# Two-layer decoder trunk, first attention unit: evictions placed behind the next tile's norm, projections issued in halves

## The chip, the cores and the metric

The kernel runs as one program on all 8 cores of one Trainium2 chip. Each core has its own share of the work and no core waits for another within the program. The metric is the device time of the slowest core in microseconds, as a median over runs. Profiles show one execution, on its slowest core (core 7 here), with times counted from the start of its span.

## The reference

The reference is one inference step of a two-layer trunk with 4 prompts of 4096 tokens and 128 single-token samples, width 1024. Layer 0 has the attention, which is what this case is about:

```python
h = rms_norm(x, g_mix[i]) * (1 + sc1) + sh1          # norm, then adaLN scale and shift
qkv = (h @ w_qkv).reshape(batch, n_tok, N_GROUPS, 3, HEADS_PER_GROUP, HEAD_DIM)
for g, (window, dilation) in enumerate(((128, 1), (512, 4), (2048, 16))):
    o, lse = dilated_attn_prompt(q, k, v, bias_g, window, dilation)
# ... outputs of the three groups mixed by softmax(lse), then @ w_o, gated residual
# ... then SwiGLU FFN; layer 1: convolution module and FFN; final RMSNorm
```

Each core takes one half of one prompt's queries (2048 tokens, with the 2048 tokens before them as keys), 16 samples, and all heads. `sc1` and `sh1` come from a small product of the conditioning vector with `w_mod`.

## The kernel before

**Stages.** Layer 0's attention is worked in 24 units, each one head slot of one window group, in the order of `UNITS`. For every unit the kernel projects q, k and v for all tokens out of `hT` (the normed input, kept in SBUF), then does scores, exponentials and values bank by bank. Projections of the next unit are interleaved with the attention of the present one. The output projection, both FFNs and the convolution follow.

**The norm runs once, ahead of and beside unit 0.** The 4096 tokens come in 16 tiles of 256 (`TILES`, line 145: tokens of tiles 5 to 15 first, then 4 to 0). In this text tile i is the i-th in that order. The steps of a tile are:

- load: SP loads 1 MB into a staging buffer (`load_tile`, line 2129). Buffers are reused as `STAGE` (line 146) says; the load of the next tile in a buffer is issued at the `af` step of the tile that holds it, once both engines are done with that.
- `sq` i: ScalarE squares the tile into `sq[i % 2]` (line 1186).
- `rs` i: TensorE sums the squares over the partitions with eight matmuls against ones (line 761, "square sum"), ScalarE takes logarithm and exponential to get the factor (lines 1177 and 1179), and VectorE scales the tile by it (line 1538).
- `af` i: ScalarE applies scale and shift to 2 of the 8 chunks (line 1196), VectorE to 6 (line 1547), both into `hT`.
- `own`: the same for the 16 sample columns: VectorE squares them (line 1528), TensorE sums (line 761), ScalarE takes the factor, VectorE scales and applies the affine (lines 1534, 1552, 1554).

**Projections of unit 0** are groups of matmuls, each into one PSUM bank: q0 to q4 (line 779), k0 to k5 (line 794), v0 to v5 (line 828), s0 for the samples (line 806). Groups p of q and k with 512 columns need two tiles. ScalarE empties q (line 1218), v (line 1246, and line 1244 for what is also an output) and s; VectorE empties k (line 1575, and line 1571 for what is also an output).

**What sets the order.** One list, `ORDER`, is walked by all five engines; each does its own part of every step, in order, and waits by semaphores. For unit 0 the list comes from `first_order` (line 175), which puts each group into the iteration behind the one that brings its last tile. What it yields, one line per iteration i (which has `sq` i+3, `rs` i+2, `af` i):

```text
i=1: sq4 rs3 af1 k0            i=6: sq9 rs8 af6
i=2: sq5 rs4 af2 own           i=7: sq10 rs9 af7 q2 k3 v2
i=3: sq6 rs5 af3 q0 k1 v0      i=8: sq11 rs10 af8
i=4: sq7 rs6 af4               i=9: sq12 rs11 af9 q3 k4 v3
i=5: sq8 rs7 af5 q1 k2 v1      i=10: sq13 rs12 af10 q4 k5 v4 s0 v5
```

Tiles 11 to 15 are normed among the steps of unit 0's attention (`S` scores, `V` values) and unit 1's projections (`second_groups`, line 192).

**Banks.** Modulation products, square sums and all projection groups share four PSUM banks, taken in turn (`mm = Banks(psum, [0, 1, 2, 3], ...)`, line 668). `take` (line 90) hands out the next of the four, and `clear` (line 104) gives the waits on whoever emptied it last:

```python
def take(self, key):
    b = self.numbers[self.i % len(self.numbers)]
    self.i += 1
```

**The first scores** need the unit's bias table `Eb`, which SP loads at its step `s0`/`load_bias` (line 2144), behind the store of v4's output rows on its queue.

Of the kernel before, what the change touches and what calls it, by code (L numbers as in the profile page):

```python
# [49 lines left out]
def pieces(t0, t1, step=512):  # L50
    out = []
    t = t0
    while t < t1:
        n = min(step, t1 - t)
        out.append((t, n))
        t += n
    return out
# [117 lines left out]
def first_order(groups, q_pieces, k_pieces):  # L175


    last = {}
    for x in groups:
        if x[0] in ("q", "k"):  # L180
            last[x] = tiles_ready(*(q_pieces if x[0] == "q" else k_pieces)[x[2]])
        elif x[0] == "v" and x[2] < 5:
            last[x] = tiles_ready(1536 + 512 * x[2], 512)
    out = [("sq", 0), ("sq", 1), ("mod", 0), ("rs", 0), ("mod", 1), ("sq", 2), ("rs", 1), ("mod", 2), ("mod", 3), ("cols", 0)]
    for i in range(11):
        out += [("sq", i + 3), ("rs", i + 2), ("af", i)] + [("own",)] * (i == 2)
        if i > 0:
            out += [x for x in groups if last.get(x) == i - 1]
    return out + [x for x in groups if last.get(x) == 10] + [x for x in groups if x not in last]


def second_groups(groups):
# [161 lines left out]
def emit(known):  # L354
# [73 lines left out]
    sq = [lo.alloc("sq0", [128, KC, 256], BF16)]  # L428
# [153 lines left out]
    ORDER = first_order(UNIT_GROUPS[0], Q_PIECES, K_PIECES[units[0][1]])  # L582
    for u in range(24):
# [4 lines left out]
        k = len(steps_u) // 5  # L588
        for i in range(5):
            ORDER += (mods[i - 2:i - 1] if 2 <= i < 4 else []) + steps_u[i * k:(i + 1) * k if i < 4 else len(steps_u)]  # L590
        if u == 11:
            ORDER += [("cols", idx) for idx in range(1, 4)]
    ORDER += [("V", 23, 8), ("xv", JOBS - 1), ("F", 7, 4), ("M", 7, 3), ("M", 7, 4)]
    CHUNKS = pieces(0, 2080)
    NORM_ARGS = {"n1": (0, 0, 0), "f0": (1, 0, 24), "m1": (2, 1, 0), "f1": (3, 1, 24)}
    HALVES = ((0, 1), (2, 3))
# [13 lines left out]
    for x, s, h in ((("gu", 0, 0, 2), "m1", 0), (("p1", 0, 0), "m1", 1), (("gu", 1, 0, 2), "fin", 0)):  # L610
        i = GATE_I[x]
# [47 lines left out]
    with contextlib.ExitStack() as st:  # L659
# [80 lines left out]
        def tensor_program(pe):  # L740
# [146 lines left out]
            def denominators(slot, c):  # L887
                n = CHUNKS[c][1]
                ps = mm.take(("den", slot, c))
# [29 lines left out]
            for step in ORDER:  # L919
                if step[0] == "xs":  # L920
                    job_scores(step[1])
                elif step[0] == "xv":
                    job_values(step[1])
                elif step[0] == "mod":
                    mod_tile(step[1])
                elif step[0] == "rs":
                    square_sum(step[1], 256)
                elif step[0] == "own":
                    square_sum(16, NS)
                elif step[0] == "q":  # L930
                    project_q(step[1], step[2])
                elif step[0] == "k":
                    project_k(step[1], step[2])
                elif step[0] == "s":
                    project_samples(step[1])
                elif step[0] == "v":
                    project_v(step[1], step[2])
                elif step[0] == "S":
                    scores(step[1], step[2])
                elif step[0] == "V":  # L940
                    values(step[1], step[2])
                elif step[0] == "F":
                    denominators(step[1], step[2])
# [215 lines left out]
        def scalar_program(act):  # L1159
# [139 lines left out]
                act.wait_ge(*nd.full.at(("xv", n)))  # L1299
                act.activation(num[:, g * 8 + slot, b:b + 4], nd.of(("xv", n))[:, 0:4], AF.Copy).then_inc(*nd.act.tick(("xv", n)))  # L1300

            for step in ORDER:
                if step[0] == "xs":
                    job_exp(step[1])
                elif step[0] == "xv":
                    job_keep(step[1])
                elif step[0] == "mod":
                    mod_tile(step[1])
                elif step[0] == "sq":
                    squares(step[1])  # L1310
                elif step[0] == "rs":
                    rstd_of(step[1], 256)
                elif step[0] == "af":
                    affine(step[1])
                elif step[0] == "own":
                    rstd_of(16, NS)
                elif step[0] == "q":
                    store_q(step[1], step[2])
                elif step[0] == "s":
                    store_samples(step[1])  # L1320
                elif step[0] == "v":
                    store_v(step[1], step[2])
                elif step[0] == "S":
                    if step[1] == 0 and step[2] == 0:
                        for w in tile_done(10):
                            act.wait_ge(*w)
                        exp_bias(0)
                    exp_scores(step[1], step[2])
                    if step[2] == 2 and step[1] + 1 < len(units):
                        exp_bias(step[1] + 1)  # L1330
                elif step[0] == "V" and step[1] % 3 == 0:
                    first_group(step[1], step[2])
                elif step[0] == "F":
                    reciprocal(step[1], step[2])
# [178 lines left out]
        def vector_program(dve):  # L1513
# [12 lines left out]
            def own_squares():  # L1526
                dve.wait_ge(*xs_ld.at("xs"))
                dve.tensor_tensor(sq_own[:], xs_sb[:], xs_sb[:], ALU.mult).then_inc(*own_sq.tick("sq"))

            def scale_tokens(i):  # L1530
                dve.wait_ge(*rstd_done.at(i))
                if i == 16:
                    dve.wait_ge(*own_sq.at("sq"))
                    dve.tensor_tensor(xs_sb[:], xs_sb[:], rstd_own[:].unsqueeze(1).broadcast_to([128, KC, NS]), ALU.mult).then_inc(*own_sq.tick("mul"))
                    return
                dve.wait_ge(*sq_done.at(i))
                for k0, k1, x in stage_parts(i):
                    ins = dve.tensor_tensor(x[:], x[:], rstd1[i % 2][:].unsqueeze(1).broadcast_to([128, k1 - k0, 256]), ALU.mult)
                ins.then_inc(*mul_dve.tick(i))
# [87 lines left out]
                dve.tensor_tensor(dst, acc[:, c0:c0 + n], psm[:, c0:c0 + n],  # L1627
                                  ALU.mult).then_inc(*ot_done.tick((slot, c)))

            for step in ORDER:  # L1630
                if step[0] == "rs":
                    scale_tokens(step[1])
                elif step[0] == "af":
                    affine(step[1])
                elif step[0] == "own":
                    own_squares()
                    scale_tokens(16)
                    sample_affine()
                elif step[0] == "cols":
                    dve.wait_ge(*mm.act.at(("mod",) + MODS[3 if step[1] == 0 else 23]))  # L1640
                    scale_columns(step[1])
                elif step[0] == "k":
                    store_k(step[1], step[2])
                elif step[0] == "S":
                    weigh(step[1], step[2])
                elif step[0] == "V" and step[1] % 3 > 0:
                    add_group(step[1], step[2])
                elif step[0] == "M":
                    divide(step[1], step[2])
# [779 lines left out]
```

## Time and profile before

| | |
|---|---|
| median of 3 runs | 2421.82 us (2419.24 to 2424.88) |
| profiled execution | 2423.05 us |
| its span, core 7 (slowest) | 2421.5 us (cores 2400.6 to 2421.5) |
| mean granted TensorE clock of the cores | 0.965 to 0.970 of full speed |
| TensorE matmuls busy | 2183.8 us, 90% of the span |
| VectorE, ScalarE, GpSimd busy | 888.0, 935.8, 666.5 us |
| chain that ended last | PE 76%, DMA 7%, issue 5%, DVE 4%, ACT 4% |

In the rows, PE is TensorE's matmuls, PEld its weight loads, DVE is VectorE, ACT ScalarE, POOL GpSimd, and SP the engine that issues most loads (SPq is its queue). L779 is line 779 of the kernel before. `ps_b` is a PSUM bank. A timeline row gives start and length of an instruction, or of several alike in a row, and in brackets how long the engine stood idle before it and what released it. Instructions of one engine overlap a little, so the distance of two starts is often shorter than the length shown. PEclk is the granted clock as a share of full speed, averaged over a stretch; the clock itself has two levels, 1.2 and 2.4 GHz.

### The profile page before, as it was taken

The page shows a single profiled execution, that of the slowest core. Times are in us where ns is not written, and L with a number is a line of the kernel's source. Part 1 is how long each engine was busy: PE and PEld are TensorE (multiplying, and loading weights), DVE is VectorE, ACT ScalarE, POOL GpSimd, SP SyncE. Part 2 cuts the span into 40 slices and gives each one's busy share as a digit, 9 for nine tenths or more (in the row PEclk, how much of TensorE's full clock was granted, in tenths as well). Part 3 has the DMA queues.
Part 4 walks back from the last instruction along what each step waited for, and adds up shares of the span by engine and source line. Part 5 has one row for each costly group of instructions (what it writes and reads, how often), then busy time and mean ns, then how long its engine had stood idle before and what let it go on. Part 6 is the DMA issues. An engine that isn't in the chain of part 4 may idle for free.

```text
span 2421.5 us, 50053 instructions; the slowest of 8 cores (2400.6 to 2421.5 us)
## 1 busy us (share of the span) xinstructions
PE 2183.8 (90%) x18299; PEld 1267.4 (52%) x18299; DVE 888.0 (37%) x1493; ACT 935.8 (39%) x1945; POOL 666.5 (28%) x934
## 2 busy tenths in 40 slices
PE   1568999999999999868999999989779899999996
PEld 1336666767767776634444444446436344444443
DVE  1643433333443444444221222136437522112222
ACT  2543444444445444426221233136457523121211
POOL 2004555655343444510111211121143011121102
PEclk9889999999999999879999999999989899999998
DMA  9625788887445445571665256356595157627824
GB/s 183 178 62 94 136 130 142 131 155 121 88 89 93 91 75 100 97 143 41 82 94 83 43 76 88 57 86 122 89 153 100 39 70 94 88 42 103 125 55 107
DMA packets 281740, 238.88 MB, mean 99 GB/s; under 512 B 51488, under 2 KB 252704, under 8 KB 281504
## 3 DMA queue, kind: packets, MB, share of 16 engines
q0 software_dynamic: 191968, 151.39, 45.7%
q1 hardware_dynamic: 89536, 84.30, 11.8%
q8 instruction: 155, 2.54, 0.4%
q14 instruction: 81, 0.66, 0.1%
HBM read 345.45 MB, written 41.54 MB: 160 GB/s over the span
## 4 chain that ended last, share of the span: by engine, by line
PE 76%; DMA 7%; issue 5%; DVE 4%; ACT 4%; SPq 2%; POOL 2%; DVEq 0%; ACTq 0%; POOLq 0%
PE ps_b L1011 25%; PE ps_b L1034 13%; PE ps_b L828 9%; PE ps_b L794 8%; PE ps_b L779 6%; PE ps_b L1058 3%; PE ps_b L1078 2%; PE ps_b L876 2%; PE ps_b L850 1%; DMA x_mod<-xT 1%; DMA wst<-w_mod 1%; SPq L2132 1%; DMA Vx<-cv 1%; DMA koutT<-kst 1%; DMA Kx<-ckT 1%
## 5 line engine op out<-in xcount | busy, mean ns | idle before, releaser
L1011 PE MATMUL ps_b<-hF,wg 128*128 128x512 bf16 x1408 | 332.5, 379 | 1.9 <-ACT hF L1390 1.8
L1011 PE MATMUL ps_b<-hF,wu 128*128 128x512 bf16 x1408 | 332.6, 379 | 0.0
L1034 PE MATMUL ps_b<-aT,wd 128*128 128x512 bf16 x1408 | 306.9, 379 | 0.0
L1734 DVE TENSOR_TENSOR aT<-gsb,ps_b 128x512 bf16<-128x512 f32 x176 | 120.8, 687 | 454.3 <-PE ps_b L1011 426.5
L828 PE MATMUL ps_b<-wq,hT 128*128 128x128 bf16 x4416 | 285.2, 223 | 0.7 <-DVE KT L1575 0.7
L794 PE MATMUL ps_b<-hT,wq 128*128 128x512 bf16 (+2 forms) x1216 | 272.8, 369 | 10.7 <-DMA wq<-wqkv 5.4
L828 PEld LDWEIGHTS ps_b<-wq,hT 128*128 128x128 bf16 x4416 | 269.5, 126 | 2.3 <-issue 0.8
L1595 DVE TENSOR_TENSOR Pb<-Pf,Eb 128x512 bf16<-128x512 f32 x192 | 135.6, 706 | 362.9 <-ACT Pf L1258 273.4
L1408 ACT ACTIVATE gsb<-ps_b 128x512 f32<-128x512 f32 x176 | 105.0, 597 | 373.0 <-PE ps_b L1011 372.9
L1011 PEld LDWEIGHTS ps_b<-hF,wu 128*128 128x128 bf16 x1408 | 137.8, 98 | 166.1
L1034 PEld LDWEIGHTS ps_b<-aT,wd 128*128 128x128 bf16 x1408 | 136.4, 98 | 162.2
L2044 POOL DMA_DIRECT2D wg<-w_gate x44 | 38.9, 885 | 659.0 <-PE ps_b L1011 388.5
L779 PE MATMUL ps_b<-hT,wq 128*128 128x512 bf16 (+1 forms) x960 | 197.2, 350 | 23.6 <-DVE hT L1547 19.8
L1011 PEld LDWEIGHTS ps_b<-hF,wg 128*128 128x128 bf16 x1408 | 134.0, 98 | 158.1 <-issue 3.0
L1353 ACT ACTIVATE sqr<-xr 128x512 bf16<-128x512 f32 x120 | 73.4, 626 | 292.9 <-DVE xr L1686 172.0
L1686 DVE SCALAR_TENSOR_TENSOR xr<-ps_b,modT,xr 128x512 f32<-128x512 f32 x96 | 71.6, 749 | 274.5 <-PE ps_b L1034 260.1
L794 PEld LDWEIGHTS ps_b<-hT,wq 128*128 128x128 bf16 x1216 | 108.6, 99 | 117.7 <-issue 24.2
L1995 POOL TENSOR_TENSOR psm<-psm,Pb 128x256 f32<-128x256 f32 x128 | 94.4, 738 | 237.1 <-DVE Pb L1595 236.9
L1258 ACT ACTIVATE Pf<-ps_b 128x512 f32<-128x512 f32 (+1 forms) x216 | 119.0, 551 | 90.3 <-PE ps_b L850 79.0
L779 PEld LDWEIGHTS ps_b<-hT,wq 128*128 128x128 bf16 x960 | 78.2, 99 | 100.9 <-issue 34.6
L1246 ACT ACTIVATE Vb<-ps_b 128x512 bf16<-128x512 f32 x144 | 82.9, 577 | 111.1 <-PE ps_b L828 109.7
L1575 DVE CAST KT<-ps_b 128x512 bf16<-128x512 f32 x144 | 95.6, 665 | 55.0 <-PE ps_b L794 54.7
(243 smaller groups left out, 2894.5 us busy)
## 6 DMA issues: line engine op xcount, KB each, us to landing
wst<-w_mod POOLq DMA_DIRECT2D x96, 256.0 KB, 7.1
wg<-w_gate POOLq DMA_DIRECT2D x44, 512.0 KB, 7.6
wu<-w_up POOLq DMA_DIRECT2D x44, 512.0 KB, 10.0
wd<-w_down POOLq DMA_DIRECT2D x32, 704.0 KB, 6.4
wq<-wqkv POOLq DMA_DIRECT2D x24, 768.0 KB, 10.2
Kx<-ckT POOLq DMA_DIRECT2D x96, 128.0 KB, 4.4
Vx<-cv POOLq DMA_DIRECT2D x96, 128.0 KB, 4.8
koutT<-kst SPq DMA_DIRECT2D x40, 256.0 KB, 3.0
```

Source lines behind the costliest of these rows:

```text
L779: ins = pe.matmul(ps[:, :n], wq[b][:, k, 0:128], hT[:, k, t0:t0 + n], start=(k == 0), stop=(k == KC - 1))
L794: ins = pe.matmul(ps[:, :n], wq[b][:, k, 128:256], hT[:, k, t0:t0 + n], start=(k == 0), stop=(k == KC - 1))
L828: ins = pe.matmul(ps[:, qi * 128:(qi + 1) * 128], hT[:, k, tlo:tlo + 127 * r + 1:r], wq[b][:, k, 256:384], start=(k == 0), stop=(k == KC - 1))
L1011: ins = pe.matmul(ps[:], wt[:, k, j % 2 * 128:j % 2 * 128 + 128], hcols(hF, p)[:, k, :], start=(k == 0), stop=(k == KC - 1))
L1034: ins = pe.matmul(ps[:], wd[q % 2][:, j, :], aT[:, j, p % 2 * 512:p % 2 * 512 + 512], start=(j == 0), stop=(j == NJ - 1))
L1246: ins = act.activation(Vb[u % 2][:, i * 4:i * 4 + ng, :], ps, AF.Copy)
L1258: ins = act.activation(Pf[bi % 2][:, :cols], sc.of((u, j))[:, :cols], AF.Exp)
L1408: act.activation(t[:], mm.of(key)[:], AF.Silu).then_inc(*mm.act.tick(key))
L1575: dve.tensor_copy(by_residue(KT[u % 2], r)[:, :, t0 // r:(t0 + n) // r], ps[:, :n].rearrange("p (m res) -> p res m", res=r)).then_inc(*mm. ...
L1595: dve.tensor_tensor(pb[:].rearrange("p (s e q) -> p s e q", s=2, e=2), pf[:].rearrange("p (s e q) -> p s e q", s=2, e=2), band, ALU.mult). ...
L1734: dve.tensor_tensor(aT[:, j, p % 2 * 512:p % 2 * 512 + 512], gsb[GATE_I[step] % 2][:], mm.of(("up", l, j, p))[:], ALU.mult).then_inc(*mm.d ...
L1995: pool.tensor_tensor(tok, tok, parts[0], ALU.add).then_inc(*half_sum.tick((u, j)))
```

## The change

Three things are edited.

1. `first_order` no longer issues all groups that have become ready behind `af` at once. They go onto a list `ready`, and from iteration 3 on the first half of it is issued in each iteration.
2. The sample column norm, one step `own` before, is three steps in iterations 2, 3 and 4: squares on VectorE; sum and factor on TensorE and ScalarE; scaling and affine on VectorE.
3. ScalarE and VectorE walk a second list, `DRAINS`, made from `ORDER` by `behind_tiles`: steps q, k, v and s are held back, steps `sq`, `rs`, `af` and `own` pass them, and what is held is put out behind the next `af`, or ahead of any other step. TensorE, GpSimd and SP still walk `ORDER`.

```diff
@@ first_order
     out = [("sq", 0), ("sq", 1), ("mod", 0), ("rs", 0), ("mod", 1), ("sq", 2), ("rs", 1), ("mod", 2), ("mod", 3), ("cols", 0)]
+    ready = []
     for i in range(11):
-        out += [("sq", i + 3), ("rs", i + 2), ("af", i)] + [("own",)] * (i == 2)
-        if i > 0:
-            out += [x for x in groups if last.get(x) == i - 1]
-    return out + [x for x in groups if last.get(x) == 10] + [x for x in groups if x not in last]
+        out += [("sq", i + 3), ("rs", i + 2), ("af", i)] + [("own", i - 2)] * (2 <= i < 5)
+        ready += [x for x in groups if last.get(x) == i - 1]
+        if i >= 3:
+            n = (len(ready) + 1) // 2
+            out, ready = out + ready[:n], ready[n:]
+    return out + ready + [x for x in groups if last.get(x) == 10] + [x for x in groups if x not in last]
+
+
+def behind_tiles(order):
+    out, held = [], []
+    for x in order:
+        if x[0] in ("q", "k", "v", "s"):
+            held.append(x)
+        elif x[0] in ("sq", "rs", "af", "own"):
+            out.append(x)
+            if x[0] == "af":
+                out, held = out + held, []
+        else:
+            out, held = out + held + [x], []
+    return out + held
@@ emit
+    DRAINS = behind_tiles(ORDER)
@@ tensor_program and scalar_program
-                elif step[0] == "own":
+                elif step == ("own", 1):
@@ scalar_program and vector_program
-            for step in ORDER:
+            for step in DRAINS:
@@ vector_program
-                elif step[0] == "own":
+                elif step == ("own", 0):
                     own_squares()
+                elif step == ("own", 2):
                     scale_tokens(16)
                     sample_affine()
```

The list that TensorE walks from iteration 1 on is then the following, with the order of ScalarE and VectorE under it. k steps are VectorE's evictions, q, v and s steps ScalarE's.

```text
ORDER    i=1: sq4 rs3 af1                 i=6: sq9 rs8 af6 k2
         i=2: sq5 rs4 af2 own0            i=7: sq10 rs9 af7 v1 q2
         i=3: sq6 rs5 af3 own1 k0 q0      i=8: sq11 rs10 af8 k3
         i=4: sq7 rs6 af4 own2 k1         i=9: sq12 rs11 af9 v2 q3
         i=5: sq8 rs7 af5 v0 q1           i=10: sq13 rs12 af10 k4 v3 q4 k5 v4 s0 v5

DRAINS   i=3: sq6 rs5 af3 own1            i=7: sq10 rs9 af7 k2
         i=4: sq7 rs6 af4 k0 q0 own2      i=8: sq11 rs10 af8 v1 q2
         i=5: sq8 rs7 af5 k1              i=9: sq12 rs11 af9 k3
         i=6: sq9 rs8 af6 v0 q1           i=10: sq13 rs12 af10 v2 q3 k4 v3 q4 k5 v4 s0 v5
```

Further on, in unit 1, the evictions of q0, q2 and q3 of that unit change places with a norm step beside them; everything else stays.

## Rows read from the trace of the kernel before

**Rows 1.** The page: its span, and TensorE's busy tenths in 40 slices.

```profile
span 2421.5 us, 50053 instructions; the slowest of 8 cores (2400.6 to 2421.5 us)
...
PE   1568999999999999868999999989779899999996
```

**Rows 2.** Windows of 20 us: busy time of each engine, granted clock, DMA.

```profile
core 7: us, PE busy (x) PEld busy (x) DVE busy (x) ACT busy (x) POOL busy (x), PEclk, DMA share, GB/s
...
80.00:100.00 20.00, 12.14 (x85) 6.98 (x82) 11.92 (x24) 11.72 (x18) 0.54 (x1) 0.83 0.62 155
...
120.00:140.00 20.00, 12.96 (x70) 6.25 (x69) 8.23 (x15) 5.35 (x8) 0.00 (x0) 0.71 0.00 1
...
180.00:200.00 20.00, 19.28 (x246) 15.45 (x245) 9.71 (x21) 9.28 (x22) 2.77 (x4) 1.00 0.25 76
```

**Rows 3.** TensorE's waits, 0 to 260 us: total, times, longest.

```profile
PE ps_b L761 <- ACT sq L1186: 27.6, 10, 6.7
PE ps_b L779 <- DVE hT L1547: 19.8, 4, 7.0
PE ps_b L761 <- DVE sq_own L1528: 7.8, 1, 7.8
```

**Rows 4.** Timeline of ScalarE in one round of the loop.

```profile
96.59 0.60 ACT L1246 ACTIVATE Vb<-ps_b 128x512 bf16<-128x512 f32 x1 [4.08 <-PE ps_b L828]
97.08 1.90 ACT L1186 ACTIVATE sq<-x_psm 128x2048 bf16<-128x2048 f32 x1
98.88 0.47 ACT L1177 ACTIVATE rstd<-ps_b,epsc 128x256 f32<-128x256 f32 x1
...
100.75 1.89 ACT L1186 ACTIVATE sq<-x_edge 128x2048 bf16<-128x2048 f32 x1
```

**Rows 5.** Timeline of VectorE: sample squares, tile scales, one affine, one k eviction.

```profile
73.62 0.28 DVE L1528 TENSOR_TENSOR sq_own<-xs_sb 128x128 bf16<-128x128 f32 x1
...
77.96 2.29 DVE L1538 TENSOR_TENSOR x_value<-x_value,rstd 128x2048 f32<-128x2048 f32 x1 [1.23 <-ACT rstd L1179]
...
88.02 2.35 DVE L1538 TENSOR_TENSOR xlow<-xlow,rstd 128x1024 f32<-128x1024 f32 x2
...
94.81 0.69 DVE L1575 CAST KT<-ps_b 128x512 bf16<-128x512 f32 x1 [2.50 <-PE ps_b L794]
100.03 2.29 DVE L1538 TENSOR_TENSOR x_acc<-x_acc,rstd 128x2048 f32<-128x2048 f32 x1 [4.52 <-ACT rstd L1179]
102.24 2.02 DVE L1547 TENSOR_SCALAR hT<-x_key,Acol,modT 128x256 bf16<-128x256 f32 x6
104.17 2.28 DVE L1538 TENSOR_TENSOR x_psm<-x_psm,rstd 128x2048 f32<-128x2048 f32 x1
...
130.93 2.29 DVE L1538 TENSOR_TENSOR x_mod<-x_mod,rstd 128x2048 f32<-128x2048 f32 x1 [4.52 <-ACT rstd L1179]
```

**Rows 6.** Timeline of TensorE: square sums, the sample sum, q, k and v groups.

```profile
51.82 1.87 PE L761 MATMUL ps_b<-sq,ones_b 128*128 128x256 bf16 x8 [2.05 <-ACT sq L1186]
...
74.04 0.36 PE L761 MATMUL ps_b<-sq_own,ones_b 128*128 128x16 bf16 x8 [7.84 <-DVE sq_own L1528]
...
99.13 1.03 PE L761 MATMUL ps_b<-sq,ones_b 128*128 128x256 bf16 x8 [1.76 <-ACT sq L1186]
104.40 3.49 PE L779 MATMUL ps_b<-hT,wq 128*128 128x512 bf16 x8 [4.24 <-DVE hT L1547]
...
138.54 1.89 PE L794 MATMUL ps_b<-hT,wq 128*128 128x512 bf16 x8
140.27 1.95 PE L828 MATMUL ps_b<-wq,hT 128*128 128x128 bf16 x32
```

**Rows 7.** SP's queue: the issue of tile 6, and its time to landing.

```profile
49.88 9.09 SPq L2132 DMA_DIRECT2D x_key<-xT  x1
...
DMA to landing us min/median/max: 18.6/18.6/18.6
```

**Rows 8.** The chain that ended last: the bias table and the last tile.

```profile
143.68 4.88 DMA Eb<-ebias
...
157.09 6.45 DMA x_mod<-xT
```

More of the change, by code:

```diff
@@ L1314, in scalar_program @@
                     affine(step[1])
-                elif step[0] == "own":
+                elif step == ("own", 1):
                     rstd_of(16, NS)
@@ L1628, in divide @@
                                   ALU.mult).then_inc(*ot_done.tick((slot, c)))
-            for step in ORDER:
+            for step in DRAINS:
                 if step[0] == "rs":
@@ L1634, in vector_program @@
                     affine(step[1])
-                elif step[0] == "own":
+                elif step == ("own", 0):
                     own_squares()
+                elif step == ("own", 2):
                     scale_tokens(16)
```

## The prediction, made before the changed kernel ran

> **What bounds the kernel now.** I read the page first. TensorE is busy 90% of the span, and the forty slices of 60.5 us show where it is not: the first four read 1, 5, 6 and 8, and of the rest two read 6, two 7 and all others 8 or 9 [rows 1]. This change acts within the first four, so there is idle time to win. The edited order reaches from tile 5 to the last tile, about 60 to 180 us. The windows give the shape of that stretch: from 80 to 100 and from 120 to 140 us TensorE is busy 12.1 and 13.0 of 20 us, at a mean granted clock of 0.83 and 0.71, and VectorE (11.9 and 8.2 us) and ScalarE (11.7 and 5.4 us) are not full either, while the DMA engines fall from a share of 0.62 to 0.00 [rows 2]. By 180 us TensorE is full at a clock of 1.00 [rows 2]. No engine is at its limit between 80 and 140 us, so the time there is a chain of waits.
>
> The waits name it: TensorE stood 27.6 us for ScalarE's squares, 19.8 us for VectorE's affine output and 7.8 us once for the sample squares [rows 3]. The timelines then show one loop, run once per two tiles. TensorE ends q, k and v of a pair; ScalarE empties the v bank at 96.59, only then squares the next tile at 97.08, takes the factor from 98.88 [rows 4]; VectorE scales at 100.03, applies the affine at 102.24 [rows 5]; only then can TensorE start the next q at 104.40, 4.24 us idle [rows 6]. The groups of TensorE and the norm of the next tiles hardly overlap. VectorE's scales of tiles 7, 9 and 12 at 88.02, 104.17 and 130.93 put two tiles 16.15 us apart and the next three 26.76 us [rows 5]: some 8.6 us per tile.
>
> **The part removed: groups and evictions in the way of the norm.** In the new order TensorE gets at most two groups between two square sums, and an eviction stands behind the next tile's square, factor and affine on ScalarE and VectorE. No instruction is added or lost. The loop becomes a recurrence, and I work it out with the durations of before.
>
> What limits it is the ring of four PSUM banks. Every square sum and every group takes the next bank, and waits until what held it four takes earlier is emptied. In the new order these takes run: sum 6, k1, sum 7, v0, q1, sum 8, k2, sum 9, v1, q2, sum 10, k3, sum 11, v2, q3, sum 12, with k0 and q0 ahead. So sums 7, 8, 10, and 12 take the banks of k0, k1, k2, k3, which VectorE now empties only behind its affine; sums 9 and 11 take those of v0 and v1, which ScalarE empties behind its affine. These are the waits that the change adds. Behind a sum on TensorE stand the next groups, and behind the factor stands VectorE's whole chain.
>
> *A step that waits for a k bank*, from the start of one factor's logarithm to the next: 1.15 us to VectorE's scale (98.88 to 100.03 [rows 4, 5]), scale 2.21 (100.03 to 102.24), affine 1.93 (102.24 to 104.17), k eviction 0.69 [rows 5], 0.14 to TensorE's start (the sample squares end at 73.90, their sum starts at 74.04), square sum 1.03 [rows 5, 6], and 0.1 to ScalarE, an estimate by that same hand-over: 7.25 us. A sum took 1.87 where the clock was low (51.82) [rows 6]; with that the step is 8.09.
>
> *A step that waits for a v bank*: logarithm, exponential and affine 1.87 (98.88 to 100.75), v and q evictions 0.49 each (96.59 to 97.08), square 1.80 (97.08 to 98.88) [rows 4]: 4.65 us, with the sum hidden beside the square. TensorE has k2 or k3 to run first; at the lower clock that is 3.49 us, as for the q at 104.40, and 1.87 for the sum: about 5.4 us. VectorE needs 4.14 us there and waits a little.
>
> So a pair costs 11.9 us (13.5 with the dearer terms) where it cost 16.15.
>
> **The start.** Sample squares, sum and scaling come apart. Before, sum 5 stood on TensorE behind the sample sum, which waited 7.84 us for VectorE's squares at 73.62, behind affine 2 [rows 5, 6]. Now sum 5 goes ahead. ScalarE's square 6 follows affine 2 at about 69.6 (tile 6 was issued at 49.88 and landed 18.6 us later, at 68.5 [rows 7]), and VectorE scales tile 5 right behind affine 2 and the sample squares, at 73.6 in place of 77.96 [rows 5]. Tile 6: VectorE is free at 77.7; ScalarE waits for the sample sum until 74.3, takes some 0.5 for it and 2.0 for square 7, then 1.15: 77.9. (The 0.5 and 2.0 are estimates, by 0.88 for a full factor and 1.9 for a square in one piece.) Tile 7: affine 4 and k0 end at 82.2 on VectorE, sum 7 starts on an idle TensorE at 82.35, I take 1.87, and its logarithm starts at 84.3, the scale at 85.45 (before 88.02). The sample scaling, three short instructions with waits between, an estimated 1.5 us on VectorE by the 0.28 of the sample squares, lies in that wait and costs nothing; without the cover it would cost its 1.5.
>
> **The sum.** Logarithm 7 at 84.3; plus 7.25, 4.65, 7.25, 4.65, 7.25 for 8 to 12: 115.35. Scale 12 at 116.5 (before 130.93), affine 10 ends at 120.7. k4 and v3 fill TensorE meanwhile (1.89 and 1.95). Then q4, k5, v4: 1.73, 1.73 (138.54 to 140.27) and 1.95 end at 126.3, where v4 ended at 142.2 (140.27 and 1.95) [rows 6]: 15.9 us gained, the top. The bottom has the dearer terms: three sums at 1.87 (2.5 us), two v-bank steps at 5.4 (1.5), q4 at 3.49 (some 1.5), 5.5 us in all: 10.4 us gained. The rows lie at both levels: a sum behind 1.76 us idle took 1.03, one behind 2.05 us idle in a thin stretch 1.87; q behind 4.24 us idle took 3.49 [rows 6]. The new idle times before sums 8, 10, 12 (2 us or less at 8, 2 to 3 at the others) lie between, so I take the middle, **13.2 us**. Up to 2 us more are lost if v3 ends late.
>
> Behind v4 nothing shortens or absorbs it: the bias table is issued on SP behind v4's store and lands 4.88 us later, and the first exponential waits for it; the last tile's load waits for affine 11 at 157.09 and the chain stands 6.45 us on it [rows 8]. Both move along. In unit 1, three q evictions change places with a norm step on ScalarE (0.49 each at most); I cost them at nothing, since that 6.45 us load wait covers the first and no bank is due behind the others, and at 0.5 us each without cover. Loads on SP: tiles 11 and 12 are asked for after affines 3 and 4, at about 77.8 and 82.1, and are needed at 98 and 106; a tile lands in 6.45 us on a free queue [rows 8] and 18.6 on a full one [rows 7], and between 80 and 140 us the DMA engines have room [rows 2]. POOL's load of the second unit's weights, behind affine 5, goes out some us earlier and isn't needed before 127. On SP and POOL nothing else stands behind a moved step.
>
> The profiled execution took 2423.05 us (span 2421.5), 1.23 over the median of 2421.82. Less 13.2: 2409.9 for such an execution, and **2408.6 us** as a median. Its own range is 2404 to 2414, by the two ends and the spread of the runs.
>
> **Rivals.**
> 1. *The ring doesn't bind.* Then VectorE's work sets the pace from scale 6: six times 4.14, plus k evictions of 0.18 and three of 0.6, plus 1.5 for the samples: scale 12 at 106.2, 24.7 us gained, 2397 us. For it: TensorE would have only about 25 us of work there (six sums of 1.03, ten groups of 1.9). Against it: four banks in the code, and the takes counted above. 7 in 100.
> 2. *TensorE stays at its lower clock level (1.2 GHz) through the stretch.* Granted 0.71 to 0.83 with a third of its time idle [rows 2] means part of it was there. Then a k-bank step is v and q, at 3.9 (twice 1.95, an estimate) and 3.49, plus the sum 1.97: 9.4 us; a v-bank step 5.5; logarithm 8 at 93.7, 12 at 123.5; k4, v3, q4, k5, v4 end at 141.9, against 142.2. No change: 2421.5 us, 8 in 100. Against it: the v group at 140.27 took 1.95, and TensorE is busier now.
> 3. *The same level lasts into the attention of unit 0*, and the kernel is slower. Place: 180 to 200 us of before, where TensorE is busy 19.28 us at 1.00 [rows 2]. Run at half, it adds up to 19 us: 2440 us. It decides from 5 us of such work at half speed beyond the stretch. Against it: that stretch starts alike in both. 5 in 100.
> 4. *Part of the gain is lost*: a v3 that ends late, or transfers of several cores that meet: 5 to 8 us gained, 2414 to 2417. 12 in 100.
>
> The rows show sums at 1.03 behind idle gaps of 1.76 us [rows 6], so short gaps left the clock up. The Trainium skill, "TensorE: Matmul & The Clock Gate", section "A second HAM failure mode: psum-queue depth-cycling", says that cycling through banks with small idle times between groups makes the clock oscillate between its two levels and loses throughput. That speaks against shorter bursts of groups; by it the bottom of the sum (10.4 us gained, 2411.4 us) or rival 2 would hold.
>
> **How the numbers follow.** The forecast has 68 in 100. About 0.2% (4.8 us) is what a measurement of this kernel can tell from no change. Faster by more: forecast, rival 1 and rival 4, 0.87; within: rival 2, 0.08; slower: rival 3, 0.05. The range for 8 in 10 joins forecast and rival 4: 2403 to 2417.
>
> **What would show it.** Scales 5, 6, 7 near 73.6, 77.9, 85.5; scales from there 7.3 and 4.7 us apart in turn; VectorE idle about 3 us before scales 8, 10 and 12, with TensorE's sums waiting for a k eviction; TensorE never waiting for the sample squares; v4 ending near 129 in place of 142.2; the bias table landing 13 us earlier; from there an equal distance. Equal steps of 4 to 5 us show rival 1; sums of 1.87 and v groups over 3 us show rival 2. I am wrong if TensorE fills the stretch, or if a later load takes the time back.

## The result, and the profile after

The changed kernel took 2408.57 us as a median of 16 runs, the kernel before, run beside it, 2424.53. The ratio is 0.9935 with a 95% interval of 0.9916 to 0.9955, so by 2424.53 it is 15.8 us faster (10.9 to 20.4). The forecast was 2408.6 us, or 13.2 us faster than the 2421.8 known then. That the time agrees to less than 0.1 us is luck: the kernel before came out 2.7 us slower in these runs than was known, and the gain 2.6 us larger than forecast, and the two cancel. Single runs far above these, from a slower state of the chip, are left out of the ratios.

The profiled execution took 2409.42 us; its longest core is core 2, where the rows shown before are of core 7. Lines of `kernel.py` have moved by 20 or so: L781 is the square sum, L799, L814 and L848 are q, k and v, L1558 is VectorE's scale, L1595 its k eviction, L1197 the logarithm of the factor.

The page of the kernel after, answering to [rows 1]:

```profile
span 2407.9 us, 49824 instructions; the slowest of 8 cores (2380.2 to 2407.9 us)
...
PE   1578998999999999779999999989779799999996
```

The third slice (121 to 182 us) went from 6 to 7; slices are too coarse for more, so the windows come next. Windows of the same kernel, core 2, answer to [rows 2]; the third, 15 us earlier, stands for the 180 to 200 us of the kernel before:

```profile
80.00:100.00 20.00, 14.27 (x110) 10.12 (x112) 14.37 (x29) 11.89 (x17) 0.54 (x1) 0.83 0.69 164
100.00:120.00 20.00, 12.58 (x96) 7.82 (x97) 13.44 (x23) 11.04 (x18) 0.00 (x0) 0.91 0.34 98
...
165.00:185.00 20.00, 19.82 (x242) 15.50 (x243) 10.46 (x23) 10.08 (x22) 2.78 (x4) 1.00 0.31 81
```

The kernel before, core 7, had in the second of these stretches:

```profile
100.00:120.00 20.00, 9.76 (x68) 5.43 (x67) 14.11 (x23) 12.71 (x19) 0.00 (x0) 0.78 0.36 106
```

From 80 to 100 us TensorE is busy 14.3 us where it was 12.1, and VectorE 14.4 where it was 11.9; from 100 to 120 us TensorE is busy 12.6 us where it was 9.8. The waits of TensorE from 0 to 260 us answer to [rows 3]:

```profile
PE ps_b L781 <- ACT sq L1206: 33.5, 7, 7.9
PE ps_b L781 <- DVE KT L1595: 8.3, 3, 3.6
PE ps_b L781 <- DVE KT L1593: 3.6, 1, 3.6
PE ps_b L781 <- DVE sq_own L1548: 3.6, 1, 3.6
...
PE ps_b L781 <- ACT QT L1238: 2.8, 1, 2.8
PE ps_b L781 <- ACT Vb L1266: 2.2, 2, 1.1
```

The 19.8 us that q groups waited for the affine output are gone. In their place stand waits that the kernel before didn't have: square sums waiting for a k eviction (L1595 three times, 8.3 us, and L1593, the small k0, once, 3.6 us) and for a v eviction (2.2 us). Those are the ring of banks. The sample sum still waits 3.6 us for its squares, where it was 7.8. TensorE's timeline around the sums of tiles 7 to 10 and 12, which answers to [rows 6]:

```profile
81.71 1.86 PE L781 MATMUL ps_b<-sq,ones_b 128*128 128x256 bf16 x8 [3.64 <-DVE KT L1593]
83.37 3.62 PE L848 MATMUL ps_b<-wq,hT 128*128 128x128 bf16 x32
...
90.03 1.03 PE L781 MATMUL ps_b<-sq,ones_b 128*128 128x256 bf16 x8 [1.25 <-DVE KT L1595]
90.90 1.89 PE L814 MATMUL ps_b<-hT,wq 128*128 128x512 bf16 x8
93.91 1.03 PE L781 MATMUL ps_b<-sq,ones_b 128*128 128x256 bf16 x8 [1.12 <-ACT Vb L1266]
...
102.23 1.03 PE L781 MATMUL ps_b<-sq,ones_b 128*128 128x256 bf16 x8 [3.60 <-DVE KT L1595]
...
114.28 1.86 PE L781 MATMUL ps_b<-sq,ones_b 128*128 128x256 bf16 x8 [3.44 <-DVE KT L1595]
```

VectorE's scales of tiles 5 to 12 in the same kernel answer to [rows 5]:

```profile
72.78 2.29 DVE L1558 TENSOR_TENSOR x_value<-x_value,rstd 128x2048 f32<-128x2048 f32 x1
77.12 2.29 DVE L1558 TENSOR_TENSOR x_key<-x_key,rstd 128x2048 f32<-128x2048 f32 x1
84.88 2.36 DVE L1558 TENSOR_TENSOR xlow<-xlow,rstd 128x1024 f32<-128x1024 f32 x2 [2.43 <-ACT rstd L1199]
92.37 2.29 DVE L1558 TENSOR_TENSOR x_acc<-x_acc,rstd 128x2048 f32<-128x2048 f32 x1 [2.59 <-ACT rstd L1199]
97.00 2.29 DVE L1558 TENSOR_TENSOR x_psm<-x_psm,rstd 128x2048 f32<-128x2048 f32 x1 [0.39 <-ACT rstd L1199]
104.57 2.29 DVE L1558 TENSOR_TENSOR x_edge<-x_edge,rstd 128x2048 f32<-128x2048 f32 x1 [2.74 <-ACT rstd L1199]
...
109.20 2.29 DVE L1558 TENSOR_TENSOR x_mod<-x_mod,rstd 128x2048 f32<-128x2048 f32 x1 [0.39 <-ACT rstd L1199]
...
117.45 2.29 DVE L1558 TENSOR_TENSOR x_mod<-x_mod,rstd 128x2048 f32<-128x2048 f32 x1 [3.42 <-ACT rstd L1199]
```

The forecast had scales at 73.6, 77.9 and 85.5, then steps of 7.25 and 4.65 us in turn. Here they are 7.49 (84.88 to 92.37), 4.63, 7.57, 4.63 and 8.25, and VectorE stands idle 2.4 to 3.4 us before each scale whose sum waited for a k bank, and 0.39 before scales 9 and 11, whose sums waited for a v bank.

One core's start depends on when its first tiles land, so all further comparisons are means over the 8 cores of a profiled execution. Four moments serve: the start of scale 5, of scale 12, of the first scores on TensorE (S0), and of GpSimd's halo copy that ends unit 0 (end 0), each read from the timelines of the eight cores.

| kernel | scale 5 | scale 12 | scale 5 to 12 | S0 | end 0 | ratio to before (95%) |
|---|---|---|---|---|---|---|
| before | 77.67 | 130.60 | 52.93 | 143.52 | 200.48 | 1 |
| after | 72.81 | 117.77 | 44.96 | 128.62 | 185.53 | 0.9935 (0.9916 to 0.9955) |

S0 comes 14.90 us earlier and end 0 14.95: what was won ahead of S0 is kept through unit 0. Over the whole span the mean of the cores falls from 2412.0 to 2395.4 us, 16.6 us, so behind unit 0 nothing is given back either. The steps between scales 7 and 12, as means over the eight cores, are 7.49, 4.63, 8.06, 4.63 and 7.93.

### The profile page after: what moved, and what is told of

It is laid out like the page before. It is cut to its first block, busy times and chain, and to the rows that moved or that the text cites. A ratio compares the mean times of both kernels' runs of the same rounds, so it can differ in the third digit from the quotient of the medians.

```text
span 2407.9 us, 49824 instructions; the slowest of 8 cores (2380.2 to 2407.9 us)
## 1 busy us (share of the span) xinstructions
PE 2165.7 (90%) x18070; PEld 1268.0 (53%) x18299; DVE 890.7 (37%) x1493; ACT 934.6 (39%) x1945; POOL 664.3 (28%) x934
## 4 chain that ended last, share of the span: by engine, by line
PE 76%; DMA 7%; issue 5%; ACT 4%; DVE 4%; SPq 2%; POOL 2%; DVEq 0%; ACTq 0%; POOLq 0%
PE ps_b L1031 25%; PE ps_b L1054 13%; PE ps_b L848 10%; PE ps_b L814 8%; PE ps_b L799 6%; PE ps_b L1078 3%; PE ps_b L1098 2%; PE ps_b L870 2%; PE ps_b L896 2%; SPq L2153 1%; DMA Vx<-cv 1%; DMA koutT<-kst 1%; DMA Kx<-ckT 1%; ACT hF L1410 1%; PE ps_b L1130 1%
## 5 line engine op out<-in xcount | busy, mean ns | idle before, releaser
L848 PE MATMUL ps_b<-wq,hT 128*128 128x128 bf16 x4416 | 286.9, 223 | 0.5 <-ACT Vb L1266 0.4
L814 PE MATMUL ps_b<-hT,wq 128*128 128x512 bf16 (+2 forms) x1176 | 264.8, 367 | 9.2 <-DVE KT L1595 5.3
L848 PEld LDWEIGHTS ps_b<-wq,hT 128*128 128x128 bf16 x4416 | 271.0, 126 | 1.7 <-issue 0.9
L799 PE MATMUL ps_b<-hT,wq 128*128 128x512 bf16 (+1 forms) x924 | 184.2, 339 | 6.8 <-DVE KT L1595 3.1
L814 PEld LDWEIGHTS ps_b<-hT,wq 128*128 128x128 bf16 x1216 | 108.4, 99 | 110.6 <-issue 16.3
L799 PEld LDWEIGHTS ps_b<-hT,wq 128*128 128x128 bf16 x960 | 76.5, 97 | 76.1 <-issue 6.2
L1595 DVE CAST KT<-ps_b 128x512 bf16<-128x512 f32 x144 | 95.8, 666 | 49.2 <-PE ps_b L814 48.8
## 6 DMA issues: line engine op xcount, KB each, us to landing
wq<-wqkv POOLq DMA_DIRECT2D x24, 768.0 KB, 10.4
```

What stands on the lines that cost most here:

```text
L799: ins = pe.matmul(ps[:, :n], wq[b][:, k, 0:128], hT[:, k, t0:t0 + n], start=(k == 0), stop=(k == KC - 1))
L814: ins = pe.matmul(ps[:, :n], wq[b][:, k, 128:256], hT[:, k, t0:t0 + n], start=(k == 0), stop=(k == KC - 1))
L848: ins = pe.matmul(ps[:, qi * 128:(qi + 1) * 128], hT[:, k, tlo:tlo + 127 * r + 1:r], wq[b][:, k, 256:384], start=(k == 0), stop=(k == KC - 1))
L1595: dve.tensor_copy(by_residue(KT[u % 2], r)[:, :, t0 // r:(t0 + n) // r], ps[:, :n].rearrange("p (m res) -> p res m", res=r)).then_inc(*mm. ...
```

## The experiments

All ratios are against runs of the kernel before on the same chip. The moments are of one profiled execution each, and not all of them ran on the same chip; gains in microseconds are taken from the ratio, by 2424.53. Each edit is on the changed kernel if nothing else is said.

### Groups in halves alone: evictions back in the common order

```diff
-            for step in DRAINS:     # scalar_program, vector_program
+            for step in ORDER:
```

> The groups issued in halves and the sample norm in three parts are kept; the evictions stand again in the one order of all engines, behind their groups. Theory (the ring of four banks sets the pace of the changed kernel, because k and v banks are emptied only behind the next affine): with the evictions early no square sum waits for a bank; a step is either 3.7 us (ScalarE's square, factor, affine) to 4.8 us (VectorE) or 6.1 us (sum, v, q, their evictions, square), 7.9 with a cold q. Scale 12 comes 5 to 8 us earlier than in the changed kernel on the same core; 15.7 us + 5 to 8 us gained on the kernel before, about 2403 us against 2424. Rival (placing the evictions behind the norm is what gains): without it most of the gain goes, under 6 us gained, 2418 us or more, and ScalarE waits for a v eviction before every second square, as before.

Measured: ratio 0.9900 (0.9871 to 0.9929). Scale 5 at 73.73, scale 12 at 108.59, 34.86 us behind it, S0 at 121.04. By the moments this is 7.6 us ahead of the changed kernel at S0; by time it is 24.2 us gained against 15.8, with intervals that overlap a little. Scale 12 comes 9.2 us earlier than in the changed kernel, a little more than the 5 to 8 expected. The part of the change that the title puts first, the evictions behind the norm, takes time away from it. TensorE's waits between 75 and 115 us, core 4, for the run without it:

```profile
PE ps_b L798 <- DVE hT L1566: 9.3, 3, 3.9
PE ps_b L813 <- issue: 0.2, 1, 0.2
```

No sum waits for a bank; q groups wait for the affine output, as before the change, 3 times here. VectorE in core 0 of this run:

```profile
83.88 2.35 DVE L1557 TENSOR_TENSOR xlow<-xlow,rstd 128x1024 f32<-128x1024 f32 x2
...
88.08 2.29 DVE L1557 TENSOR_TENSOR x_acc<-x_acc,rstd 128x2048 f32<-128x2048 f32 x1
...
92.82 2.28 DVE L1557 TENSOR_TENSOR x_psm<-x_psm,rstd 128x2048 f32<-128x2048 f32 x1
...
99.53 2.29 DVE L1557 TENSOR_TENSOR x_edge<-x_edge,rstd 128x2048 f32<-128x2048 f32 x1 [2.48 <-ACT rstd L1198]
```

Steps of 4.20 and 4.74 us are VectorE's own work; only the 6.71 us step has idle time, where ScalarE waits for q2 before its next square, and the factor stands behind that square. Core 0 is the dearest here: over the eight cores that step is 5.42 us as a mean. The rival, that most of the gain would go, falls.

### Evictions alone: q, k and v issued together as before, sample norm in one step

```diff
-        out += [("sq", i + 3), ("rs", i + 2), ("af", i)] + [("own", i - 2)] * (2 <= i < 5)
-        ready += [x for x in groups if last.get(x) == i - 1]
-        ...
+        out += [("sq", i + 3), ("rs", i + 2), ("af", i)] + [("own",)] * (i == 2)
+        if i > 0:
+            out += [x for x in groups if last.get(x) == i - 1]
```

> Only the order of ScalarE and VectorE is changed (evictions behind the next tile's square, factor and affine); TensorE issues q, k and v together as before, sample norm in one step. Theory (ring): a pair saves 1.2 us of v eviction and square before the factor, and loses some 0.7 us because k's bank is emptied behind the affine; 1 to 3 us gained in all, no measurable change, about 2422 us. Rival (the evictions are what gains): 10 us or more gained, 2414 us or less.

Measured: ratio 0.9983 (0.9957 to 1.0010), not told apart from no change. S0 at 140.91, 2.6 us ahead of before, within the 1 to 3 us of the ring theory and far from the rival's 10. Moving the evictions without thinning the groups only trades one wait for another: TensorE, core 0, 75 to 145 us, has square sums waiting for a q eviction and q groups for a k eviction:

```profile
PE ps_b L778 <- ACT QT L1235: 8.1, 3, 2.8
PE ps_b L796 <- DVE hT L1564: 5.7, 1, 5.7
PE ps_b L796 <- DVE KT L1592: 3.6, 2, 1.8
```

### Sample norm back in one step, and sample norm alone

```diff
-        ... + [("own", i - 2)] * (2 <= i < 5)
+        ... + [("own",)] * (i == 2)
```

> The changed kernel with the sample norm back in one step behind affine 2. Theory: square sum 5 waits again for the sample squares, scale 5 comes some 4.3 us later and every step behind it with it, so 4 us of the gain go: 11 to 12 us gained on the kernel before, about 2413 us. Rival (the start doesn't matter, the ring's waits swallow it): same time as the changed kernel, 2408 to 2409 us.

Measured: ratio 0.9963 (0.9936 to 0.9990), S0 at 133.03 against 128.62: 4.4 us back of the changed kernel, where 4.3 was expected. From scale 5 to scale 12 it takes 44.75 us against 44.96, so the loop is the same and the delay is all in its start. The ratio itself doesn't tell it from the changed kernel; the moments do.

The other way round, the kernel before with nothing but the sample norm in three parts:

```diff
-        ... + [("own",)] * (i == 2)
+        ... + [("own", i - 2)] * (2 <= i < 5)
```

> The kernel before with only the sample norm in three parts. Theory: sum 5 runs early, but q0, k1 and v0 still stand between it and square 7 and hold it: about 1 to 1.5 us gained, no measurable change. Rival (sample norm is worth its 4.3 us by itself): 4 us or more gained.

Measured: ratio 1.0009 (0.9987 to 1.0031), S0 at 143.43 against 143.52: nothing, not even the 1 to 1.5 us expected. Scale 5 came at 73.85, 3.8 us early, and scale 12 at the old place. ScalarE's v0 eviction shows where it went: core 0 of this run, then core 0 of the kernel before.

```profile
69.70 1.91 ACT L1202 ACTIVATE sq<-x_key 128x2048 bf16<-128x2048 f32 x1 [0.38 <-DMA x_key<-xT]
79.30 0.60 ACT L1262 ACTIVATE Vb<-ps_b 128x512 bf16<-128x512 f32 x1 [5.02 <-PE ps_b L844]
```

```profile
74.03 1.91 ACT L1186 ACTIVATE sq<-x_key 128x2048 bf16<-128x2048 f32 x1
79.29 0.60 ACT L1246 ACTIVATE Vb<-ps_b 128x512 bf16<-128x512 f32 x1 [1.41 <-PE ps_b L828]
```

Square 6 moved up by 4.3 us, and the v0 eviction, ahead of square 7, stayed at 79.3; ScalarE waits 5.02 us for it in place of 1.41. So the 4.4 us of the sample norm exist only once the groups are thinned: the parts of this change don't add, and taking one away says more than trying it alone.

### Eight banks instead of four ahead of the first scores

This measures the disputed cost by itself. The four banks of scores and values are idle until S0, so the ring may use them, and hands them over there.

```diff
-        mm = Banks(psum, [0, 1, 2, 3], steps("mm_full"), ...)
+        mm = Banks(psum, list(range(8)), steps("mm_full"), ...)
@@ tensor_program
                 elif step[0] == "S":
+                    if step[1:] == (0, 0):
+                        for b in range(4, 8):
+                            for w in mm.drained(mm.holds[b]):
+                                pe.wait_ge(*w)
+                        mm.numbers = [0, 1, 2, 3]
                     scores(step[1], step[2])
```

> The changed kernel with a ring of eight PSUM banks in place of four for all work ahead of the first scores (then four again). Theory (the ring sets the pace): no square sum waits for a bank, VectorE runs on without idle time, scale 12 comes 32 us behind scale 5 in place of 44.7, so 12 to 13 us less than the changed kernel: about 2396 us against 2424 of before. Rival (something else spaces the steps, such as ScalarE's order or the clock): same time as the changed kernel within 3 us.

Measured: ratio 0.9904 (0.9872 to 0.9935). Scale 12 comes 32.90 us behind scale 5, against 44.96 with four banks: 12.1 us, as expected. S0 is at 118.40, 10.2 us ahead of the changed kernel, though scale 5 came 1.0 us later in this run. The ratio alone does not tell it from the changed kernel (0.9916 to 0.9955). VectorE, core 4:

```profile
81.12 2.35 DVE L1563 TENSOR_TENSOR xlow<-xlow,rstd 128x1024 f32<-128x1024 f32 x2
...
85.92 2.28 DVE L1563 TENSOR_TENSOR x_acc<-x_acc,rstd 128x2048 f32<-128x2048 f32 x1
...
90.06 2.29 DVE L1563 TENSOR_TENSOR x_psm<-x_psm,rstd 128x2048 f32<-128x2048 f32 x1
...
94.79 2.30 DVE L1563 TENSOR_TENSOR x_edge<-x_edge,rstd 128x2048 f32<-128x2048 f32 x1
```

No idle time is left in front of any: VectorE's own work, 4.14 to 4.80 us per tile, sets the pace here. That settles the cause of the 7.5 us steps. It also is rival 1 of the prediction, seen in a kernel where it holds. It holds not everywhere: in cores 0, 1 and 6 the step to scale 10 is 5.7 to 6.0 us (in core 0, q2 took 2.89 us and the sum behind it 1.76).

The same ring under the kernel before:

> The kernel before with the ring of eight banks ahead of the first scores. Theory: its loop waits for no bank but for the v eviction ahead of the next square, so nothing changes: within 1.5 us of the kernel before. Rival (four banks are short in both): 5 us or more faster.

Measured: ratio 0.9997 (0.9979 to 1.0015), 52.49 us from scale 5 to 12 against 52.93. The old loop waits for no bank. And under groups in halves with early evictions:

> Groups in halves, evictions in the one order of all engines (the run halves_only), with the ring of eight banks. Theory: with evictions early the ring of four was no bound, so the same as that run within 1.5 us: about 2400 us. Rival: another 4 us or more.

Measured: ratio 0.9911 (0.9881 to 0.9942), 35.02 us against 34.86. No bank wait there either. So eight banks are worth 12 us of the loop to one order and nothing to the other two: the shortage is made by emptying banks late.

### Five banks

The edit is as above, with `range(5)` and `range(4, 5)`. The same replacement also reached the list of cores in the launch line at the end of the file; the result has all eight cores.

> The changed kernel with five PSUM banks in place of four ahead of the first scores. Theory: what counts is whose bank a sum takes. With five, sums take banks of earlier sums and never wait for an eviction; only groups k2 and k3 wait for the k eviction before them, which holds sums 9 and 11 until 9.4 us behind scales 7 and 9 where VectorE alone needs 8.9. Scale 12 comes 33 to 34.5 us behind scale 5: nearly all that eight banks gave (32.9 against 45.0), about 11 us less than the changed kernel, ratio about 0.989 to 0.990. Rival (the number of banks counts, four of eight steps' worth each): a quarter of it, scale 12 some 42 us behind scale 5, ratio 0.9925.

Measured: ratio 0.9930 (0.9878 to 0.9982), too wide to tell anything but faster than before. The moments tell: 35.27 us from scale 5 to 12 as a mean (33.8 in core 4, 37.2 in core 0), 9.7 of the 12.1 us of eight banks. The expectation was 33 to 34.5, which three of the eight cores meet, and the rival's 42. One bank more does most of it, since it changes whose bank a square sum takes. TensorE's waits in core 4, 75 to 115 us, name k and v groups (L814, L848) and no square sum but the sample's:

```profile
PE ps_b L781 <- DVE sq_own L1553: 4.1, 1, 4.1
PE ps_b L814 <- DVE KT L1600: 4.1, 2, 2.7
PE ps_b L814 <- ACT hT L1221: 2.3, 1, 2.3
PE ps_b L848 <- DVE KT L1598: 1.7, 1, 1.7
```

### Evictions behind the factor, ahead of the affine

```diff
-            if x[0] == "af":     # behind_tiles
+            if x[0] == "rs":
                 out, held = out + held, []
```

> The changed kernel, four banks, with the held evictions put out behind the next tile's square and factor (on VectorE: behind the scale), ahead of its affine. Theory (ring): a step that waits for a k bank falls from 7.5 us to about 5.5, since the affine's 1.93 us leave the path; three such steps, 6 us less than the changed kernel, about 2403 us against 2424. Rival (the affine must come first, since groups wait for its output): same as or slower than the changed kernel.

Measured: ratio 0.9899 (0.9868 to 0.9931), scale 5 to 12 in 35.61 us: 9.4 us less than the changed kernel where 6 were expected. The steps in core 4 (start of scales 7 to 10):

```profile
87.36 2.35 DVE L1558 TENSOR_TENSOR xlow<-xlow,rstd 128x1024 f32<-128x1024 f32 x2
...
93.00 2.29 DVE L1558 TENSOR_TENSOR x_acc<-x_acc,rstd 128x2048 f32<-128x2048 f32 x1 [0.74 <-ACT rstd L1199]
...
97.64 2.29 DVE L1558 TENSOR_TENSOR x_psm<-x_psm,rstd 128x2048 f32<-128x2048 f32 x1 [0.41 <-ACT rstd L1199]
...
103.13 2.29 DVE L1558 TENSOR_TENSOR x_edge<-x_edge,rstd 128x2048 f32<-128x2048 f32 x1 [0.66 <-ACT rstd L1199]
```

A k-bank step takes 5.64 and 5.49 us, as expected. S0 is 7.2 us ahead of the changed kernel. What I had missed is that there are four of them (sum 7, on k0's bank, is one), and that with gaps of 1.5 us in place of 3.6 the sums run at 1.03 us, where some of the changed kernel's took 1.86.

### What is late next: the bias table and the last tile

Two edits on top of eight banks. The bias table first:

```diff
@@ sync_program
-                elif step == ("s", 0):
-                    load_bias(0)
                 elif step[0] == "af":
+                    if step[1] == 8:
+                        load_bias(0)
```

> The run ring8, with the first bias table loaded at affine 8 in place of behind v4's store. Theory (the 4 to 5 us that ScalarE waits for the table ahead of the first scores lie on the path): the first scores' exponential follows TensorE's first scores within 1.5 us instead of 4.8, 4 us less than ring8: 25 and 4 us gained on the kernel before, ratio about 0.988. Rival (the load of the last tile or the projections hold the end, the table is hidden): same as ring8, ratio 0.990.

Measured: ratio 0.9893 (0.9857 to 0.9929), not told from eight banks alone. The first exponential follows S0 by 0.90 us instead of 5.13, so the wait itself is gone, but end 0 comes at 174.22 against 174.97: 0.75 us, not 4. The rest went in two places. S0 was 2.1 us later in this run (scale 5 0.7 us later, the loop 0.95 us longer), so the first exponential came only 2.2 us earlier, and the load of the last tile took longer. The chain, core 0, eight banks and then with the early table:

```profile
131.40 5.43 DMA x_mod<-xT
```

```profile
130.07 8.40 DMA x_mod<-xT
```

As a mean of the cores that load takes 5.76 us in the first and 7.25 in the second. What made it slower in the second wasn't tried.

Then the last tile, staged in the buffer that only tile 5 used:

```diff
-... "mod1", "key", "low", "mod0")     # STAGE
+... "mod1", "key", "low", "value")
@@ store_v
+                if i == 0 and u == 1:
+                    for w in tile_done(15):
+                        act.wait_ge(*w)
```

> The run ring8_bias, with the last tile staged in the buffer that only tile 5 used, so that its load goes out behind affine 5 in place of affine 11 (and one wait added where that buffer's room is first written for unit 1). Theory (the load of 6 to 8 us behind affine 11 lies on the path, TensorE idle 6 us): square 15 waits no more, 5 to 7 us less than ring8_bias, ratio about 0.9855 to 0.986. Rival (VectorE's chain of k stores and affines takes its place): under 2 us less.

Measured: ratio 0.9862 (0.9838 to 0.9886), 33.5 us less than before by 2424.53 us. Square 15 comes 5.7 us behind the first exponential where it was 15.2 behind, and end 0 at 168.50, 5.7 us ahead of the run above; from S0 to end 0 it takes 45.0 us in place of 53.75. Its ratio is the lowest here, and clear of both the kernel before and the changed one. It is not told from the four kernels near 0.99 in the table below, as the intervals overlap. The part behind unit 0 is longer in it than in the others (2217.3 us as a mean over cores, 2213.9 in the run above, 2209.8 after the change, 2211.5 before), so that 3.4 of the 5.7 us are gone by the end of the span; why is left open.

| kernel | scale 5 to 12 | S0 | end 0 | ratio to before (95%) |
|---|---|---|---|---|
| evictions alone | 50.01 | 140.91 | 197.43 | 0.9983 (0.9957 to 1.0010) |
| halves alone | 34.86 | 121.04 | 177.69 | 0.9900 (0.9871 to 0.9929) |
| behind the factor | 35.61 | 121.40 | 178.63 | 0.9899 (0.9868 to 0.9931) |
| eight banks | 32.90 | 118.40 | 174.97 | 0.9904 (0.9872 to 0.9935) |
| and early table | 33.85 | 120.47 | 174.22 | 0.9893 (0.9857 to 0.9929) |
| and last tile early | 35.78 | 123.48 | 168.50 | 0.9862 (0.9838 to 0.9886) |

## Why the prediction was right, and where a step was off

**What bounds the kernel.** The reading held: a chain of waits in the first slices, and what is won there is kept (14.90 us at S0, 14.95 at the end of unit 0). One row was read too widely: the 27.6 us of waits for squares are of 0 to 260 us. In the kernel before, core 7, only this much of them lies between 75 and 140 us, while the 19.8 us for the affine output lie there whole:

```profile
PE ps_b L761 <- ACT sq L1186: 5.4, 3, 1.9
```

**The ring of four banks.** Shown: the waits stand in the profile, and eight banks take them away and 12.1 us with them. The step that waits for a k bank was put at 7.25 us, and measured 7.49 and 7.57 with a sum of 1.03, 8.25 with one of 1.86 (forecast 8.09). Most of the 0.2 to 0.3 us is in the hand-overs: from the end of the k eviction at 89.78 (89.10 and 0.68) to the sum at 90.03 is 0.25 us where I had 0.14, and 0.40 at the next; from the sum to ScalarE it is 0.16 where I had 0.1. The step that waits for a v bank was put at 4.65 and measured 4.63 twice.

**The start.** Scales 5 to 7 at 72.8, 77.1 and 84.9 in the slowest core against 73.6, 77.9 and 85.5. The 4.4 us forecast for the sample norm (77.96 to 73.6) were measured as 4.4 at S0, and shown to be worth nothing in the old order. One sign failed: TensorE was to wait for the sample squares no more, and waits 3.6 us for them. It costs nothing that shows, since ScalarE goes from affine 3 to the samples' factor and on to square 7 without idle time.

**The size.** The term that was mis-sized is how much of the dearer, lower-clock end to take. I took the middle, 13.2 us, of 10.4 and 15.9; the moments say 14.9, the times 15.8 with an interval that holds both. Of the 14.9, the start gave 4.9 where 4.4 was forecast. Of the dearer terms one part came true: over the eight cores the steps to scales 8, 10 and 12 took 7.49, 8.06 and 7.93 us, 1.7 us above three times 7.25, by the hand-overs and by the sums that ran at the lower level. Neither v-bank step cost the 5.4 us of the dearer end, and q4 ran at the full level, not at 3.49.

**A wait that was not foreseen.** Of the three q evictions of unit 1 that change places with a norm step, I had written that the load wait covers the first and that no bank is due behind the others. Both held, but behind the first a bank is due: square sum 14 takes the bank of that unit's q0, which ScalarE now empties behind affine 11. TensorE in core 2 of the kernel after:

```profile
138.36 1.86 PE L781 MATMUL ps_b<-sq,ones_b 128*128 128x256 bf16 x8 [2.75 <-ACT QT L1238]
```

All eight cores have this wait of 2.8 us. It cost nothing that shows, since square 15 waits for its load: it comes 14.1 us behind the first exponential before and 14.4 after, as means over the cores. The other doubt, that a late v3 would cost up to 2 us, was needless in this core: v3 ended at 121.06, ahead of affine 10.

**What I didn't see.** That leaving out the second list would have been better still. The recurrence gives it, once one works it out for the early evictions; I had worked out only the order before me.

**The rivals.** Rival 1 fell here and holds with eight banks. Rivals 2 and 3 fell: the granted clock was 0.83 and 0.91 in the first two windows, where it had been 0.83 and 0.78, and 1.00 from 165 to 185 us. The signs named for rival 2 did show in part: v0 took 3.62 us and two sums 1.86, but v1 and v2 took 1.95, so the lower level did not last through the stretch. Rival 4 fell, as 14.9 us were gained at S0 and none lost behind it. The Trainium skill, "TensorE: Matmul & The Clock Gate", section "A second HAM failure mode: psum-queue depth-cycling", tells of clock changes between bursts of groups. By the sums at 1.03 and 1.86 us in this trace they are there, and cost about 0.8 us each where they fall on a sum. The kernel before had them too (0.71 to 0.83 in its windows), and the bottom of the sum that this pointed to wasn't reached.

## What to carry to other kernels

Where short steps on the critical chain and long ones share a rotating set of buffers, count whose buffer each short step takes: moving the release of the long ones back lengthens the chain even when no engine is busy. Work out the recurrence for the order without the edit as well as with it, part by part; here half of the change cost 7.6 us of what the other half gave. And parts that wait on each other don't add: the sample norm was worth 4.4 us with the rest and nothing alone.

## What the runs showed of the hardware that was not expected

A v group took 3.62 us right behind 3.64 us of idle time and a sum at 1.86 us, against 1.95 elsewhere. The window over that group, in core 2 of the kernel after, has a granted clock of 0.50, so all of it ran at the lower level (1.2 GHz):

```profile
83.40:86.80 3.40, 3.40 (x34) 3.40 (x33) 1.92 (x2) 2.98 (x5) 0.00 (x0) 0.50 0.89 242
```

I had put it at 3.9 by doubling. This group took 1.86 times as long as at the full level, and a sum 1.81 times (1.86 and 1.03), not twice. The clock in TensorE's short bursts is no fixed function of the last gap: sums behind 3.60 and 3.44 us of idle time in the same core took 1.03 and 1.86 us. And the load of one tile behind affine 11 took from 5.5 to 7.7 us between the cores of the kernel after, which issue the same work, and up to 8.4 us with the early bias table.
